# Low-rank products, decay sums and the chunked recurrence of an RWKV block in another order

## What was changed

- The low-rank weights of decay and rate, of the gate's input and of the gate's output are packed on the host so that each arrives in one transfer (before: four, one and two).
- The first product with the decay and rate weights is done by token halves, right behind each half's transposes; the fillers (`stay_busy`) that stood there go.
- The gate's hidden rows 128 to 159 are made in four strips of 32 partitions, and a product with a constant `fold` adds the strips and copies the sum to all four; the gate's output uses the four strips for its four banks.
- The sixteen two-column products with `decay_of` stand between the products of the second value unit.
- The rate gain `(a - 1) * k_a` goes from GpSimd to VectorE; a few splits and elementwise steps change their order.
- Per half, the transposes of the even group stand ahead of those of the odd one, each with its own waits.
- `w1` is made before `u0`; u and y are added in separate steps, u first; the products of k and v for the state start before u is known; the last state update exists for half 0 only; the y transposes of half 0 use other banks and stand before the last u.

```diff
-RK_PE = [..., "z1", "u0", "w1", "u_0", "z_0", "u_1", "z_1", "yb"]
+RK_PE = [..., "z1", "w1", "u0", "u_0", "z_0", "u_1", "yb", "z_1"]
+RK_TURNED = [(0, 0, 0), (2, 1, 0), (1, 0, 2), (3, 1, 2), (4, 0, 4), (6, 1, 4), (5, 0, 6), (7, 1, 6)]
...
+            def decay_and_rate_tokens(s, h, c):
+
+                pe.wait_ge(tr_act if c else tr_dve, 2 * TRANS_AT["mix_r"] + h + 1)
+                w, t = ring[:, s, 0:D].rearrange("p (k n) -> p k n", k=KC), slice(h * P, (h + 1) * P)
+                for k in range(4 * c, 4 * c + 4):
+                    mm(bank[0][:, t], w[:, k, :], xt[:, k, t], k == 0 and h == 0, False)
...
                 pe.wait_ge(xi_set, 1)
-                for o, n in ((bank[5][:, 0:SEQ], slice(0, P)), (bank[7][0:32, 0:SEQ], slice(P, P + 32))):
-                    for k in range(KC):
-                        mm(o, g1[:, k, n], x[:, k, :], k == 0, k == KC - 1, signal=lo_pe if k == KC - 1 else None)
+                for k in range(KC):
+                    q = 32 * (k % 4)
+                    mm(bank[7][q:q + 32, 0:SEQ], tail[:, k, :], x[:, k, :], k < 4, k >= 4,
+                       signal=lo_pe if k == KC - 1 else None)
+                for k in range(KC):
+                    mm(bank[5][:, 0:SEQ], g1[:, k, :], x[:, k, :], k == 0, k == KC - 1,
+                       signal=lo_pe if k == KC - 1 else None)
+                pe.wait_ge(lo_act, 3)
+                mm(bank[6][:, 0:SEQ], cst("fold"), lo[:, SEQ:2 * SEQ], signal=lo_pe)
...
+            def decay_column(n):
+
+                h, k = n // KC, n % KC
+                mm(bank[4][:, 4 * k + 2 * h:4 * k + 2 * h + 2], rS[:, h, k * P:(k + 1) * P], cst("decay_of"),
+                   signal=lg_pe if n == TB * KC - 1 else None)
...
-                for n, (j, h) in enumerate(((0, 0), (0, 1), (1, 0), (1, 1))):
-                    o, t = bank[4 + n][:, :], slice(h * P, h * P + P)
-                    mm(o, lo[:, 2 * SEQ:3 * SEQ][:, t], ring[:, s, j * BANK:(j + 1) * BANK], True, False)
-                    mm(o, lo[0:32, 3 * SEQ:4 * SEQ][:, t], ring[0:32, s, D + j * BANK:D + (j + 1) * BANK], False, True,
-                       signal=lg_pe)
+                for n, (j, h) in places:
+                    mm(bank[4 + n][:, :], lo[:, 2 * SEQ:3 * SEQ][:, h * P:h * P + P],
+                       ring[:, s, j * BANK:(j + 1) * BANK], True, False)
+                for n, (j, h) in places:
+                    q = slice(32 * n, 32 * n + 32)
+                    mm(bank[4 + n][:, :], lo[q, 3 * SEQ:4 * SEQ][:, h * P:h * P + P], ring[q, s, D:D + BANK],
+                       False, True, signal=lg_pe)
...
-            def rk_transposes(t):
+            def rk_transposes(t, odd):
 
                 pe.wait_ge(rk_in, FRONT[f"half{t}"])
                 if t:
-                    for g in (0, 1):
-                        rk_wait(pe, "dve", g, "yb")
-                        rk_wait(pe, "act", g, "w1")
...
+                    rk_wait(pe, "dve", odd, "z_1")
+                    rk_wait(pe, "act", odd, "u0")
+                elif odd:
+                    pe.wait_ge(lo_act, 9)
+                else:
+                    wait_taken(pe, PROJ_AT["rwkv_v"] + 1)
+                for b, x, r0 in RK_TURNED[4 * odd:4 * odd + 4]:
...
             def s_uw(g):
                 need(g, "z1")
-                product(g, 0, 2, 0)
...
+                product(g, 0, 2, 0)
...
             half_transposes("mix_r", 0)
-            stay_busy(5, 2)
+            lora = unit()
+            decay_and_rate_tokens(lora, 0, 0)
             half_transposes("mix_r", 1)
-            stay_busy(0, 2)
-            lora = fetch(4)
-            decay_and_rate_hidden(lora)
-            gate_hidden(fetch(1))
+            decay_and_rate_tokens(lora, 0, 1)
+            decay_and_rate_tokens(lora, 1, 0)
+            decay_and_rate_tokens(lora, 1, 1)
+            decay_and_rate_hidden()
+            gate_hidden(unit())
...
             for half in range(TB):
-                rk_transposes(half)
+                pair = (2 * half, 2 * half + 1)
+                for odd in range(2):
+                    rk_transposes(half, odd)
                 for step in rk_steps:
-                    if half and step is s_yb:
-                        pe.wait_ge(gn_pool, 2)
-                        y_transposes(0)
-                    for g in (2 * half, 2 * half + 1):
+                    for g in pair:
                         step(g)
-            for g in (2, 3):
-                rk_wait(pe, "dve", g, "yb")
+                if half == 0:
+                    for g in pair:
+                        s_kv(1)(g)
+                else:
+                    pe.wait_ge(gn_pool, 2)
+                    y_transposes(0)
+                for g in pair:
+                    s_u(1)(g)
+                for g in pair:
+                    s_yb(g)
+                    if half == 0:
+                        s_z(1)(g)
+            rk_wait(pe, "dve", 2, "yb")
```

On VectorE:

```diff
-            dve.wait_ge(pool_set, COLUMN["rate_gain"])
+            w = row("k_a")
+            for h in range(TB):
+                ins = dve.scalar_tensor_tensor(out=rW[:, h, :], in0=rA[:, h, :], scalar=-1.0, in1=w,
+                                               op0=ALU.add, op1=ALU.mult)
+            row_done(ins, "k_a")
...
             def v_u(c):
                 def step(g):
                     rk_wait(dve, "pe", g, f"u_{c}")
                     rk_wait(dve, "act", g, "u0")
-                    t, (h, cols) = slice(CH * c, CH * c + CH), rk_cols(g)
-                    for par in range(2):
-                        b = rkb(g, par)[t, :].rearrange("p (y x s) -> p y x s", y=2, s=CH)
-                        u = by_parity(rk_t[g % 2][5][t, :], par)
-                        dve.tensor_tensor(u, b[:, 0, :, :], u, ALU.add)
-                        y = by_parity(rR[t, h, cols], par)
-                        ins = dve.tensor_tensor(y, b[:, 1, :, :], y, ALU.add)
-                    sig(ins, g)
+                    v_rows(g, c, 0, rk_t[g % 2][5])
+                return step
+
+            def v_y(c):
+                def step(g):
+                    h, cols = rk_cols(g)
+                    v_rows(g, c, 1, rR[:, h, cols])
                 return step
...
                 for step in (v_de, v_dtm, v_mk, v_copy("d2t", 4, 3), v_dti, v_copy("d4t", 6, 3),
                              v_plus("at", 0, 0, "dti", 1), v_one("d8", 7, 1), v_plus("b", 4, 2, "d8i", 7), v_f,
-                             v_copy("ft", 3, 1), v_one("f2t", 2, 0), v_z1, v_u(0), v_z(0), v_u(1), v_z(1), v_yb):
+                             v_copy("ft", 3, 1), v_one("f2t", 2, 0), v_z1, v_u(0), v_yz, v_u(1)):
...
+                for g in (2 * half, 2 * half + 1):
+                    v_y(1)(g)
+                    v_yb(g)
+                    if half == 0:
+                        v_z(1)(g)
```

More of the change, by code:

```diff
@@ L145, in skip_second_trunk @@
     def skip_second_trunk(self):
-        for dmas in [2] + [1] * 4:
-            self.take(dmas)
+        for _ in range(5):
+            self.take()
         self.begin_experts()
@@ L664, in lora_bank, with y_bank @@
             return bank[6 + x - 2 * h if j else 2 * x + h]
+        def y_bank(h, c):
+            return bank[6 + c if h else 2 + 4 * c]
         def rk_sum(h, j):
@@ L777, in _ @@
             ffn_n(3)
[L778 to L785, removed]
+            load((0, A["rw_decay_rate"]))
+            load((0, A["rw_gate_in"]))
             for i in (1, 0, 2):
@@ L1585, in project_rk @@
                     hi, w = [v.rearrange("p (k n) -> p k n", k=4) for v in (rk_home[x % 3], ring_r[:, s, :])]
+                    if tag == "rv" and i == 1:
+                        pe.wait_ge(rk_f, 2)
+                        wait_taken(pe, PROJ_AT["rwkv_r"] + 1)
                     for h in range(TB):
@@ L1589, in project_rk @@
                             mm(o, hi_x[:, 4 * u + k, t], hi[:, k, :], u == 0 and k == 0, False)
+                            if tag == "rv" and i == 1:
+                                decay_column(8 * h + 2 * k)
                             mm(o, hi_x[:, 4 * u + k, t], w[:, k, :], False, False)
+                            if tag == "rv" and i == 1:
+                                decay_column(8 * h + 2 * k + 1)
                     if j == 0:
@@ L1644, in rk_transposes @@
-                pe.wait_ge(wt_act, 4 * t + 4)
-                pe.wait_ge(wt_dve, 4 * t + 4)
+                    rk_wait(pe, "dve", odd, "z_1")
[5 more added lines that the diff above has]
+                for b, x, r0 in RK_TURNED[4 * odd:4 * odd + 4]:
+                    for r in (r0, r0 + 1):
+                        for y, src in enumerate(((rKK, rR), (rA, rK))[x]):
+                            c = (r % 2) * SEQ + y * P
+                            mm(bank[b][:, c:c + P], src[:, t, r * P:(r + 1) * P], ident, transpose=True,
+                               signal=wt_pe if r % 2 and y else None)
@@ L1649, in rk_bank, with turned @@
+            def turned(g):
+                n = 4 * (g // 2) + 2 * (g % 2) + 2
```

(89 more changed lines are left out.)

105 lines of the change are left out of this document (37 added, 68 removed).

## The program it belongs to

```python
xx = jnp.pad(h, ((0, 0), (1, 0), (0, 0)))[:, :-1] - h
xr, xw, xk, xv, xa, xg = [h + xx * mu[i] for i in range(6)]
r, k, v = jnp.einsum('nbsd,nde->nbse', jnp.stack([xr, xk, xv]), w_rkv)
w_log = -jnp.exp((-jax.nn.softplus(-(w0 + jnp.tanh(xw @ w1) @ w2)) - 0.5).astype(f32))
a = jax.nn.sigmoid(a0 + (xa @ a1) @ a2)              # a1, w1: 1024 x 64
g = jax.nn.sigmoid(xg @ g1) @ g2                     # g1: 1024 x 160
kk = heads(k * k_k); kk = kk / jnp.maximum(norm(kk), 1e-12)
k = k * (1 + (a - 1) * k_a)
# for each token: S = S diag(w) + (S a) b^T + v k^T ;  y = S r
y = wkv7_scan(rh, jnp.exp(heads(w_log)), kh, vh, -kk, kk * ah)
y = group_norm(y) * gn_g + gn_b
return ((y + bonus) * g) @ w_o
```

## The kernel as it stood

| | |
|---|---|
| median of three runs | 2396.22 us (2396.2 to 2396.26) |
| profiled execution, its own time | 2396.3 us |
| its span | 2394.6 us |
| TensorE busy | 2091.6 us (87%) |
| VectorE busy | 1166.0 us (49%) |
| ScalarE busy | 730.3 us (30%) |
| GpSimd busy | 254.2 us (11%) |
| mean of all DMA | 288 GB/s |

### Profiler output for the unedited kernel

The page is one execution under the profiler, slowest core; times in us unless marked ns, Lnnn a source line. Parts: engine busy times, 40 slices in busy tenths (PEclk is TensorE's granted clock), DMA queues, the critical chain, the costliest instruction groups (busy, mean ns, idle before and its releaser), DMA issues. The chain is left out here.

```text
span 2394.6 us, 39005 instructions
## 1 busy us (share of the span) xinstructions
PE 2091.6 (87%) x15754; PEld 1517.8 (63%) x15754; DVE 1166.0 (49%) x1802; ACT 730.3 (30%) x1081; POOL 254.2 (11%) x331
## 2 busy tenths in 40 slices
PE   8999999999999999999989966666699997676666
PEld 7998789988998689977885423232267653222221
DVE  7775668856885786578555211111167532111103
ACT  4434653344334643354221100000045520000001
POOL 1100111100110210025440000000000300000000
PEclk9999999999999999999999988888899999888888
DMA  8874448755874376544217999999975589999997
GB/s 340 321 263 176 159 164 323 299 184 197 324 299 167 108 281 229 171 170 141 74 39 311 384 421 421 422 422 422 421 290 182 221 344 421 421 422 422 422 422 305
DMA packets 110147, 689.68 MB, mean 288 GB/s; under 512 B 14941, under 2 KB 16285, under 8 KB 36169
## 3 DMA queue, kind: packets, MB, share of 16 engines
q1 hardware_dynamic: 89872, 618.09, 65.3%
q0 software_dynamic: 20096, 69.81, 8.1%
q10 hardware_dynamic: 56, 0.06, 0.0%
HBM read 686.80 MB, written 1.11 MB: 287 GB/s over the span
## 5 line engine op out<-in xcount | busy, mean ns | idle before, releaser
L2682 DVE TENSOR_TENSOR ring_r<-ring,B_r 128x2048 fp32r<-128x2048 f32 x188 | 426.6, 2288 | 231.4 <-ACT B_r L2040 230.8
L2040 ACT ACTIVATE B_r<-ring 128x2048 fp32r<-128x2048 f32 x188 | 354.9, 1913 | 256.6 <-PE bank L916 254.2
L916 PE MATMUL bank<-xt_r,B_r 128*128 128x256 f32 x1408 | 396.1, 282 | 3.5 <-DVE xt_r L2663 1.7
L916 PE MATMUL bank<-xt_r,ring_r 128*128 128x256 f32 x1408 | 397.9, 283 | 0.0
L916 PE MATMUL bank<-B_r 128*128 128x512 f32 (+2 forms) x1188 | 369.9, 359 | 4.2 <-DVE wks_r L2610 4.0
L916 PE MATMUL bank<-B 64*64 64x64 f32 (+6 forms) x2544 | 281.2, 316 | 10.8 <-DVE B L3372 2.9
L916 PEld LDWEIGHTS bank<-xt_r,B_r 128*128 128x128 f32 x1408 | 266.6, 189 | 6.7 <-issue 5.2
L916 PEld LDWEIGHTS bank<-xt_r,ring_r 128*128 128x128 f32 x1408 | 266.8, 189 | 0.0
L916 PE MATMUL bank<-ring,B 128*32 128x512 f32 x1136 | 215.7, 699 | 46.2 <-DMA ring<-in_moe_wgate 37.6
L916 PEld LDWEIGHTS bank<-B_r 128*128 128x128 f32 x1188 | 223.4, 188 | 42.8 <-DVE wks_r L2610 4.6
L916 PE MATMUL bank<-lo_mix_r,B_r 128*128 128x256 f32 x704 | 196.5, 282 | 0.0
(11 more groups left out here) (406 smaller groups left out, 3340.1 us busy)
## 6 DMA issues: line engine op xcount, KB each, us to landing
ring<-in_moe_wgate SPq DMA_DIRECT2D x54, 1024.0 KB, 26.0
ring<-in_moe_wdown SPq DMA_DIRECT2D x48, 1024.0 KB, 26.5
ring<-in_ffn_w_gate SPq DMA_DIRECT2D x44, 1024.0 KB, 4.9
ring<-in_ffn_w_up SPq DMA_DIRECT2D x44, 1024.0 KB, 7.8
ring<-in_ffn_w_down SPq DMA_DIRECT2D x44, 1024.0 KB, 7.8
ring<-in_moe_wup SPq DMA_DIRECT2D x40, 1024.0 KB, 26.4
wks<-in_ada_w POOLq DMA_DIRECT2D x72, 512.0 KB, 6.8
spare<-in_moe_wup SPq DMA_DIRECT2D x20, 1024.0 KB, 26.9
```

What stands on the lines that cost most here:

```text
L916: ins = pe.matmul(out, lhsT, rhs, start=start, stop=stop, skip_group_check=True)
L2040: act.activation(hi, ring[:, slot, :], ACT.Copy).then_inc(sp_hi, 1)
L2682: dve.tensor_tensor(ring_r[:, slot, :], ring[:, slot, :], f32(hi), ALU.subtract).then_inc(sp_lo, 1)
```

## Timing with the edit

Run time went down by 0.9%.

| | before | after |
|---|---|---|
| median | 2396.24 us (2396.2 to 2396.69) | 2375.13 us (2372.45 to 2376.06) |
| ratio | | 0.991 (95% interval 0.9892 to 0.9927) |
| profiled execution, its own time | 2396.3 us | 2372.45 us |
| its span | 2394.6 us | 2370.8 us |

What follows compares the result with a forecast made beforehand. The prediction took TensorE as the front's limit and placed the recurrence's chain on VectorE. Its gains, less 2 us for VectorE's load, summed to 19.3 us, or 2376.9; expecting some lost to VectorE, it said 2378 us, range 2368 to 2390.

Steps and rivals of the forecast that it cites:

- The gain carries over to the end: Expert stream behind the recurrence: its buffers come free when the recurrence ends, so stream and end shift by nearly as much.
- First low-rank products and the gate's hidden rows: Front: token-half products replacing fillers gain 2.2 us; 32-wide tails in four strips cut 7.19 us to 5.1, gaining 2.1.
- The two-column decay products hidden between the value products: Front, TensorE: sixteen products costing 3.5 us by themselves, placed between the value products' rows, gain an estimated 2.5 us.
- VectorE is more loaded by the rate gain, which it takes over from GpSimd: Front: VectorE, nearly full there, takes 2.4 us more work from GpSimd; 2 us of the gain lost.
- The gate's output: Front, TensorE: four short products side by side cut 8.39 us to about 5.3, gaining 3 us.
- Start of half 0: Recurrence, transposes and copies at the start of half 0: about 2 us gained.
- its chain of u, y and state: Half 0 on VectorE, 11.5 us with output sums: reordered u and w and early k, v products gain 2 us.
- Between the halves: End of half 0 to half 1's first scores: 3.5 of 6.1 us go, four banks turned while the other group finishes.
- The end of half 1: Half 1's chain on VectorE: reordered u and w, early k, v products and no last state update gain 4 us.
- The forecast of the other side: Two-column products stall value products, VectorE limits the front, its gains go, core queues wait: 2402 us; slower given 0.04.

## Review

### Why the prediction was near in its sum, and which of its steps failed

The forecast was 2378 us and the median is 2375.13: 21.1 us gained where 19.3 had been added up. The main cause is a shorter way to the first expert loads: the front became 13.1 us shorter and the recurrence 8.05 us, the first load that waits for the recurrence's buffers starts 21.15 us earlier (1245.74 us after, 1266.89 before), and the stream behind it keeps its rate. That the sum was near is luck: the forecast had 7.8 us for the front and 11.5 for the recurrence, and steps that failed cancelled.

- **The gain carries over to the end.** Right, by that load. But front and recurrence are not two separate gains: with the new front and the recurrence of before the kernel took 2386.73 us, 9.0 us faster than before and not 13.1, since the transposes then waited 2.23 us for the gate's copies and ran 5.35 us at a lower clock in place of 3.69.
- **First low-rank products and the gate's hidden rows: 2.2 + 2.1 us forecast, 2.85 measured.** The gate's hidden rows gained 1.9. The products by token halves were mis-sized: they gained 1.7, as TensorE waits 1.27 and 0.30 us for the transposes' copies where the fillers had stood, and 0.8 of it was lost again ahead of the gate's rows, 0.6 in a wait for VectorE's mixed input.
- **The two-column decay products hidden between the value products: 2.5 us forecast.** This step failed. The unit of the value product with them took 9.11 us; the two apart had taken 8.98. Every one of them still costs its time. What the interleaving gives is the clock: with the products in one block again the granted clock fell to half before the block had ended, with no wait ahead of it, and the decay sums took 6.0 us in place of 3.0. So the order was worth 3.3 us there (1.65 between the kernels before and after), by another mechanism than the one forecast.
- **VectorE is more loaded by the rate gain, which it takes over from GpSimd: 2 us lost forecast.** This step failed, in its sign. The stretch from the low-rank outputs to the second unit of the value product became 3.98 us shorter, because TensorE no longer waits there for a split from VectorE (2.40 us before, and a clock of 0.78 behind it). With only the order of VectorE's splits put back the front ended 2.3 us later; with the rate gain on GpSimd as well, TensorE waited 6.1 us and the front ended 8.4 us later. VectorE takes 2.4 us for the rate gain itself, but beside GpSimd's version its own instructions slow down: two subtractions took 5.40 us in place of 2.35. The forecast counted the instructions that VectorE gets and not the time that it is spared, and it gave nothing for the earlier split. How the 3.98 us divide between the two in the change itself stays open: that last kernel was slower in this stretch than the kernel before, and the rate gain was not put back alone.
- **The gate's output: 3 us forecast, 4.57 measured.** Right in its mechanism, too small in size. With long and short products in pairs again the stage took 8.39 us; the short ones fill 1.1 us next to each other and 4.5 in pairs.
- **Start of half 0: 2 us, and its chain of u, y and state: 2 us, forecast.** To the first u 0.48 us were gained. The transposes by groups let VectorE take the first scores 0.94 us sooner, and w ahead of u0 cut VectorE's wait ahead of the first u from 3.92 to 2.78 us; but a pause of TensorE of 1.39 us, which the kernel before does not have there and the forecast did not know, took most of it back. The chain from the first u on failed: it takes 11.7 us (11.5 before), as VectorE is busy for 10.6 us of it (10.3 before), and another order does not make its instructions fewer.
- **Between the halves: 3.5 us forecast, 3.25 measured** from the first u of half 0 to the first scores of half 1. Right. With the waits of both groups joined again this place lost 5.5 us and the kernel took 2384.05 us, 8.9 us more than with the change whole; 6.5 us of that stand at the start of half 1, the rest came behind it and from no edit.
- **The end of half 1: 4 us forecast, 2.83 measured** from its first u on, and 0.85 ahead of it, where VectorE's wait fell from 3.86 to 3.01 us. Right in its mechanism: without the last update and with u ahead of y VectorE is busy for 8.8 us there in place of 10.3. The other 0.6 us gained within half 1 came with a shorter pause of TensorE that the change did not aim at.

The forecast of the other side, that VectorE becomes the limit of the front, did not occur; the kernel with the rate gain on GpSimd and the earlier order of splits shows how near it was, since there VectorE held TensorE up by 6.1 us.

### What to carry to other kernels

Count on a busy engine not only the instructions that a change adds but the time that its neighbour's work costs it: under one and the same order of splits, moving 2.4 us of work from GpSimd to VectorE made VectorE's sums over the keys 5.5 us earlier. Order the small products on TensorE by what they do to the clock and to their neighbours: here short products in different row strips filled 1.1 us next to each other and 4.5 between long ones, and a block of products with two columns, which cost the same time wherever it stood, slowed the sums behind it from 3.0 to 6.0 us. A join of two groups is worth splitting where the engine that waits has the other group's work at hand; joining them again made the second half start 6.5 us later here, part of it through the clock behind the wait.

### What the runs showed of the hardware that was not expected

The clock fell behind work, not only behind waits: sixteen products of two columns kept TensorE busy by the profile (5.00 of 5 us in each window), and the eight passes behind them ran at half the rate. In the kernel with the block put back the clock fell while the last of them ran. And the same wait does not always lower it: a wait of 2.23 us ahead of the transposes of half 0 was followed by a window of 0.66 in the kernel with the recurrence of before and, in the kernel with the joined waits, by 1.00.

In half 1 TensorE pauses once without a semaphore that the profile shows. In the changed kernel

```profile
1230.53 0.74 PE L916 MATMUL bank<-wks 64*64 64x64 f32 x18 [0.72 <-issue]
```

and with the joined waits:

```profile
1231.01 0.85 PE L916 MATMUL bank<-wks,xt 64*64 64x64 f32 x22 [2.43 <-issue]
```

It was 1.63 us before, and 0.72 to 2.43 in the kernels tried; the pause of 1.39 us in half 0 of the changed kernel is of the same kind. Each lies while or just after two expert loads of 1 MB land, though not every such landing brings a pause. The DMA packets of the trace point to the cause: a queue named instruction brings 16 KB at a time, in half 1 of the changed kernel mostly every 3.4 to 4.0 us. Ahead of the pause a packet starts only 5.49 us behind the one before it (1222.57 and 1228.06 us), and with the joined waits 7.12 us (1221.54 and 1228.66), and TensorE goes on 1.4 to 1.5 us after it has landed. From 1223.7 to 1228.0 us of the changed kernel the queue of the loads is the only one that moves anything (packets, MB, share of the 16 engines):

```profile
q1 hardware_dynamic: 229, 1.74, 96.5%
```

So instructions that come late, held up by the loads, are the likely cause; no run moved the loads away, so it is not shown.
